# Two transformer blocks on one core: attention map outputs issued in pairs, a gate's silu five units later, and three small reorderings

### What does this kernel compute?

```python
# first block, mixer
o_h = hgrn2_chunkwise(q, kk, zi, logf)                        # 4 heads of 128
o_h = o_h * rsqrt(mean(o_h * o_h) + EPS) * g_h
y_hgrn = o_h * silu(zg)
...
# second block, mixer: 8 plain heads of 64 (MoBA), 4 differential heads of 128
ya = moba_attention(mq, mk, mv, moba_slopes)                  # 8 maps, out (B, 8, S, 64)
a = softmax(q1 k1 + bias) - lam * softmax(q2 k2 + bias)       # 8 maps, 4 outputs
yb = rms_norm_2(a @ v, diff_subln_g) * (1.0 - lam_init)
merged = sigmoid(ga) * (ya @ w_branch_a) + sigmoid(gb) * (yb @ w_branch_b)
x = x + rms_norm_2(merged @ w_out, norm_mix_post_g)
...
x = x + rms_norm_2(f, norm_ffn_post_g)                        # last norm, by token
```

### What was edited?

For the plain maps (m < 8), the output products of two maps are issued together after the odd one's transposes, alternating between the two halves of bank 6's rows. For that, ptm becomes two buffers, ScalarE copies both halves of bank 6 at once, and the counts of the semaphores follow. In the first block, the gate's silu moves from unit 7 to unit 12, so that the HGRN output is normed at its old place and multiplied by the gate later; the load of ScalarE's table moves from unit 8 to 13. The mixer norm's sum over partitions moves from behind unit 0 to behind the first step of unit 1. The first product of the program takes its three parts in another order, and waits for each operand alone. In the last token tile, the first half is scaled by the gain before the tile's two sums are added.

```diff
...
         mhi = at("merged_hi", [P, C, T], F32R, arena + 16 * KB)
         mlo = at("merged_lo", [P, C, T], F32R, arena + 32 * KB)
         pm = [at(f"map_p{s}", [P, 1280], F32, arena + (64 + 5 * s) * KB) for s in range(2)]
-        ptm = at("map_pt", [P, 1280], F32, arena + 74 * KB)
+        ptm = [at(f"map_pt{s}", [P, 1280], F32, arena + (74, 11)[s] * KB) for s in range(2)]
         dist = at("distance", [P, T], F32, arena + 79 * KB)
         bias = [at(f"alibi{s}", [P, T], F32, arena + (81 + 2 * s) * KB) for s in range(2)]
         ysq = at("diff_y_sq", [P, T], F32, arena + 85 * KB)
...
         sums_ready, decay_ready, qk_ready, qk_used = sem("sums_ready"), sem("decay_ready"), sem("qk_ready"), sem("qk_used")
         diag_done = sem("diag_done")
         s32_steps, scores_dve, scores_act = sem("s32_steps"), sem("scores_dve"), sem("scores_act")
-        o_done, o_copied, o_summed, o_rstd, y_steps = sem("o_done"), sem("o_copied"), sem("o_summed"), sem("o_rstd"), sem("y_steps")
+        o_done, o_copied, o_summed, o_rstd, y_steps, y_gated = sem("o_done"), sem("o_copied"), sem("o_summed"), sem("o_rstd"), sem("y_steps"), sem("y_gated")
         y1_hi, y1_ready, pt_zero = sem("y1_hi"), sem("y1_ready"), sem("pt_zero")
 
         qx_ready, sx_done, mx_ready, px_ready, px_norm = sem("qx_ready"), sem("sx_done"), sem("mx_ready"), sem("px_ready"), sem("px_norm")
...
 
                 if f == 0:
 
+                    pe.wait_ge(first_hi, 1)
+                    pe.wait_ge(n_hi_ready, 1)
+                    pe.matmul(bank[0][:, :], whi[0][:, 0:P], nhi[:, 0, :], start=True, stop=False)
+                    pe.wait_ge(first_lo, 1)
+                    pe.matmul(bank[0][:, :], wlo[0][:, 0:P], nhi[:, 0, :], start=False, stop=False)
+                    pe.wait_ge(n_ready, 1)
+                    pe.matmul(bank[0][:, :], whi[0][:, 0:P], nlo[:, 0, :], start=False, stop=False)
                     for k in range(C):
                         pe.wait_ge(n_ready, k + 1)
                         for g in range(2):
+                            if k == 0 and g == 0:
+                                continue
                             if k in (0, 4):
                                 pe.wait_ge(*((w_lo_ready, 1) if k and g else (first_lo, k // 2 + g + 1)))
                             w0 = (g * C + k) * P
...
                 def then(what, *args):
                     return lambda: what(*args)
 
-                hooks = {1: mem_sum} if v == 3 else {}
+                hooks = {1: {0: lambda: sum_over_partitions(S_MIX1)}, 3: {1: mem_sum}}.get(v, {})
                 for h in range(HEADS):
                     if v == 5 + 2 * h:
                         hooks[5] = then(hgrn_first, h)
...
                     if v == MIX1_UNITS:
                         pe.wait_ge(mem_ready, 1)
                     dense(u, pair, mnhi, mnlo, width=MEM, hooks=hooks)
-                if v == 0:
-                    sum_over_partitions(S_MIX1)
                 if v == 2:
                     pe.wait_ge(memt_ready, 4)
                     turn_rstd(7)
...
                     pe.wait_ge(rtok_ready, 2)
                     if m:
                         pe.wait_ge(map_max, 4 * m)
-                if part == 2 and m >= 2:
+                if part == 2 and m >= 3:
                     if m <= 10:
-                        pe.wait_ge(ya_copied, min(m - 1, 8))
+                        pe.wait_ge(ya_copied, max(1, min((m - 1) // 2, 4)))
                     else:
                         pe.wait_ge(yb_sq, (m - 11) // 2 + 1)
                 for i in ((3,), (2, 0), (1,))[part]:
...
                 mm.then_inc(map_turned, 1)
 
             def map_out(m):
+
                 n = m if m < 8 else 8 + (m - 8) // 2
                 pe.wait_ge(map_pt, 3 * n + 3)
                 pe.wait_ge(map_max, 4 * min(m + 2, MAPS))
-
                 pe.wait_ge(*m2_emptied(3 if m < 8 else 11))
                 for j in range(TT):
+                    cols = slice(KEYS_AT[j], KEYS_AT[j] + T - P * j)
                     if m < 8:
-                        lhs, rows = mv[:, j, 64 * m:64 * m + 64], slice(64 * (m % 2), 64 * (m % 2) + 64)
+                        for s, rows in ((0, slice(0, 64)), (1, slice(64, P))):
+                            v0 = 64 * (m - 1 + s)
+                            mm = pe.matmul(bank[6][rows, P * j:T], mv[:, j, v0:v0 + 64], ptm[s][:, cols],
+                                           start=(j == 0), stop=(j == TT - 1))
                     else:
                         h = (m - 8) // 2
-                        lhs, rows = dv[:, j, P * h:P * h + P], slice(0, P)
-                    mm = pe.matmul(bank[6][rows, P * j:T], lhs, ptm[:, KEYS_AT[j]:KEYS_AT[j] + T - P * j],
-                                   start=(j == 0), stop=(j == TT - 1))
+                        mm = pe.matmul(bank[6][:, P * j:T], dv[:, j, P * h:P * h + P], ptm[0][:, cols],
+                                       start=(j == 0), stop=(j == TT - 1))
                 mm.then_inc(av_done, 1)
 
             def map_sum(h):
...
                 if has_out(o):
                     for r in range(3):
                         hooks[3 + r] = (lambda o, r: lambda: map_turn(o, r))(o, r)
+                if has_out(o) and o % 2:
                     hooks[7] = (lambda o: lambda: map_out(o))(o)
                 if has_out(v - 6) and v - 6 >= 8:
                     scores = hooks.get(2)
...
                 if v == 3:
                     act.wait_ge(mem_scaled, C)
                     act.copy(mnhi[:, :, :], memt[:, :, :]).then_inc(mem_hi_ready, 1)
-                if v == 8:
+                if v == 13:
                     act.preload_act_table_set("natural_log_exp_and_others")
                 for h in range(HEADS):
                     if v == 7 + 2 * h:
                         act.wait_ge(o_done, h + 1)
                         if h:
-                            act.wait_ge(y_steps, 2 * h)
+                            act.wait_ge(y_steps, h)
                         act.copy(osb[:, :], bank[7][:, :]).then_inc(o_copied, 1)
                         act.activation(osq[:, :], bank[7][:, :], ACT.Square).then_inc(o_copied, 1)
                 for h in range(HEADS):
...
                         hgrn_decays(h, range(6, LEVELS))
                     if v == 3 + 2 * h:
                         hgrn_decays(h, range(1))
-                if v == 7:
+                if v == 12:
                     for ch in range(HEADS):
                         act.wait_ge(m1_dve, 8 + ch + 1)
                         act.activation(hg[:, ch, :], hg[:, ch, :], ACT.Silu).then_inc(m1_fn, 1)
                 for n, c in y1_order(v):
                     if c < 4:
-                        act.wait_ge(y_steps, 2 * c + 2)
+                        act.wait_ge(y_gated, c + 1)
                     else:
                         act.wait_ge(m1_dve, 20 + c - 4 + 1)
                     src = hq[:, c, :] if c < 4 else cv[:, c - 4, :]
...
 
             def map_copies(m):
                 n = m if m < 8 else 8 + (m - 8) // 2
-                if n:
-                    act.wait_ge(av_done, n)
+                if n >= 2:
+                    act.wait_ge(av_done, m // 2 if m < 8 else n - 4)
                 for r, (lo, hi) in enumerate(((0, 512), (512, 1024), (1024, 1280))):
                     act.wait_ge(map_turned, 3 * n + r + 1)
-                    act.copy(ptm[:, lo:hi], bank[7][:, 0:hi - lo]).then_inc(map_pt, 1)
+                    act.copy(ptm[m % 2 if m < 8 else 0][:, lo:hi], bank[7][:, 0:hi - lo]).then_inc(map_pt, 1)
 
             def map_y(m):
                 if m < 8:
-                    act.wait_ge(av_done, m + 1)
-                    rows = slice(64 * (m % 2), 64 * (m % 2) + 64)
-                    act.copy(mq[rows, m // 2, :], bank[6][rows, :]).then_inc(ya_copied, 1)
+                    act.wait_ge(av_done, m // 2 + 1)
+                    act.copy(mq[:, m // 2, :], bank[6][:, :]).then_inc(ya_copied, 1)
                 else:
                     h = (m - 8) // 2
-                    act.wait_ge(av_done, 8 + h + 1)
+                    act.wait_ge(av_done, 4 + h + 1)
                     if h:
                         act.wait_ge(yb_summed, h)
                     act.copy(dq[:, h, :], bank[6][:, :]).then_inc(yb_copied, 1)
...
                 act.copy(nhi[:, c, :], (mq[:, c, :] if c < 4 else dq[:, c - 4, :])).then_inc(y2_hi, 1)
 
             for v in range(MIX2_UNITS + 2):
-                if has_out(v - 5):
+                if has_out(v - 5) and (v - 5) % 2:
                     map_y(v - 5)
                 if v:
                     split_unit(U_MIX2 + v + 2)
...
                 if has_out(v - 4):
                     map_copies(v - 4)
                 if v == MIX2_UNITS - 2:
-                    act.wait_ge(ya_copied, 8)
+                    act.wait_ge(ya_copied, 4)
                     for c in range(4):
                         act.wait_ge(n_used, 2 * C + c + 1)
                         y2_hi_part(c)
...
```

(33 more changed lines are left out.)

### What does the profiler show before the change?

How to read it: one execution, slowest core, us unless ns; L and a number is a source line. 1 busy time by engine, 2 the same in 40 slices (tenths; PEclk the granted TensorE clock), 3 DMA queues, 4 the chain that set the end, 5 groups by cost and what they waited for, 6 DMA issues and landing times.

```text
span 1881.3 us, 23862 instructions
## 1 busy us (share of the span) xinstructions
PE 1869.5 (99%) x9422; PEld 1538.1 (82%) x9422; DVE 927.4 (49%) x1240; ACT 719.6 (38%) x990; POOL 145.2 (8%) x130
## 2 busy tenths in 40 slices
PE   9999999999999999999999999999999999999998
PEld 7888888887778888888888888777888998888887
DVE  4444431456686555644443227554656474444323
ACT  6223221364534444423222125444665462232222
POOL 0000000124430200200000003000000000000000
PEclk9999999999999999999999999999999999999999
DMA  6343332232214232333332224333332333333222
GB/s 180 89 109 91 89 107 94 90 112 81 69 55 157 71 108 90 92 110 89 90 110 90 89 90 131 108 101 101 106 105 70 90 90 99 101 89 98 104 90 79
DMA packets 214306, 184.18 MB, mean 98 GB/s; under 512 B 7685, under 2 KB 192090, under 8 KB 214234
## 3 DMA queue, kind: packets, MB, share of 16 engines
q1 hardware_dynamic: 213536, 183.13, 31.9%
q10 hardware_dynamic: 698, 0.05, 0.0%
HBM read 172.67 MB, written 2.10 MB: 93 GB/s over the span
## 4 chain that ended last, share of the span: by engine, by line
PE 95%; DVE 2%; ACT 1%; issue 1%; POOL 0%; DVEq 0%; ACTq 0%; POOLq 0%
PE bank L564 26%; PE bank L566 26%; PE bank L565 26%; PE bank L784 6%; PE bank L626 2%; PE bank L628 2%; PE bank L627 2%; PE bank L1082 1%; ACT w_hi L1184 1%; PE bank L1066 1%; PE bank L1052 1%; PE bank L1051 0%; DVE w_lo L1739 0%; PE bank L844 0%; DVE n_lo L1748 0%
## 5 line engine op out<-in xcount | busy, mean ns | idle before, releaser
L1739 DVE TENSOR_TENSOR w_lo<-w_raw,w_hi 128x2048 fp32r<-128x2048 f32 x160 | 368.0, 2300 | 704.5 <-ACT w_hi L1184 704.3
L564 PE MATMUL bank<-n_hi,w_hi 128*128 128x512 f32 (+1 forms) x1792 | 706.4, 394 | 1.5 <-DVE n_lo L1849 1.1
L566 PE MATMUL bank<-n_hi,w_lo 128*128 128x512 f32 (+1 forms) x1792 | 691.6, 386 | 0.0
L565 PE MATMUL bank<-n_lo,w_hi 128*128 128x512 f32 (+1 forms) x1792 | 691.4, 386 | 0.0
L1184 ACT CAST w_hi<-w_raw 128x2048 fp32r<-128x2048 f32 x160 | 305.5, 1909 | 594.3 <-PE bank L566 501.3
L564 PEld LDWEIGHTS bank<-n_hi,w_hi 128*128 128x128 f32 x1792 | 336.7, 188 | 71.3 <-issue 4.4
L566 PEld LDWEIGHTS bank<-n_hi,w_lo 128*128 128x128 f32 x1792 | 336.6, 188 | 68.8
L565 PEld LDWEIGHTS bank<-n_lo,w_hi 128*128 128x128 f32 x1792 | 336.9, 188 | 66.8 <-issue 3.4
L564 PE MATMUL bank<-h_hi,w_hi 128*128 (+1 forms) x352 | 137.1, 390 | 0.2
L566 PE MATMUL bank<-h_hi,w_lo 128*128 (+1 forms) x352 | 137.0, 389 | 0.0
L565 PE MATMUL bank<-h_lo,w_hi 128*128 (+1 forms) x352 | 136.9, 389 | 0.0
(11 more groups left out here) (310 smaller groups left out, 1866.9 us busy)
## 6 DMA issues: line engine op xcount, KB each, us to landing
w_raw<-in_w_in SPq DMA_DIRECT2D x68, 512.0 KB, 4.6
w_raw<-in_ffn_down SPq DMA_DIRECT2D x44, 512.0 KB, 3.9
w_raw<-in_ffn_gate SPq DMA_DIRECT2D x43, 512.0 KB, 4.0
w_raw<-in_ffn_up SPq DMA_DIRECT2D x43, 512.0 KB, 5.2
w_raw<-in_w_gate SPq DMA_DIRECT2D x22, 512.0 KB, 4.0
w_raw<-in_w_up SPq DMA_DIRECT2D x22, 512.0 KB, 5.1
w_raw<-in_w_down SPq DMA_DIRECT2D x22, 512.0 KB, 4.2
w_raw<-in_w_kv_mem SPq DMA_DIRECT2D x16, 512.0 KB, 4.5
```

What stands on the lines that cost most here:

```text
L564: pe.matmul(acc, w_hi, x_hi, start=start, stop=False)
L565: pe.matmul(acc, w_hi, x_lo, start=False, stop=False)
L566: return pe.matmul(acc, w_lo, x_hi, start=False, stop=stop)
L1739: dve.tensor_tensor(wlo[par][:, :], raw[par][:, :], whi[par][:, :].bitcast(F32), ALU.subtract).then_inc(w_lo_ready, 1)
```

### How long did it take before?

| | before |
|---|---|
| median of 3 runs | 1885.31 us |
| profiled execution, its own time | 1883.09 us |
| its span | 1881.3 us |
| TensorE (PE) busy | 1869.5 us, 99% |
| VectorE (DVE) busy | 927.4 us, 49% |
| ScalarE (ACT) busy | 719.6 us, 38% |
| GpSimd (POOL) busy | 145.2 us, 8% |
| DMA | 184.18 MB, mean 98 GB/s |
| chain that ended last | PE 95%, DVE 2%, ACT 1%, issue 1% |
| granted TensorE clock (PEclk), 40 slices | 9 tenths or more in each |

### What was predicted before the run?

TensorE was taken to bound the kernel everywhere; gains of 8.8 + 0.2 + 0.4 + 0.5, less 0.8 us for new waits, made 9.1 us, so 1876.2 us, between 1873.0 and 1882.0 (faster 0.86, within 0.2% 0.11, slower 0.03).

### What happened to the run time?

New time over old: 0.9924, so faster.

The kernel takes 1871.20 us (median of 4 runs, 1870.94 to 1871.33) against 1885.57 us (median of 4, 1883.43 to 1887.05) in the same comparison. The ratio is 0.9924, with a 95% interval from 0.9909 to 0.9940: faster by 0.6 to 0.9%. Later comparisons ran the kernel before 16 times, with a median of 1884.36 us. The profiled executions took 1883.09 and 1871.11 us, with spans of 1881.3 and 1869.3 us, so the traces account for 12.0 us; the profiled execution of before was one of its faster ones.

A forecast was written before the change was run, and what follows sets the result against it.

The forecast's parts named there:

- TensorE sets the time, and only its own time counts: Whole kernel: TensorE bounds it everywhere, busy all 125.0 us of the map stage; only TensorE time removed and end waits count.
- Different column halves run at once: Map stage, plain maps: two heads' matmuls on alternate column halves overlap; a pair takes 2.6 instead of 4.8 us, 8.8 us gained.
- whole overlap: Map stage, a pair of output products: the case that the halves overlap wholly, so a pair takes 2.4 us.
- overlap of neighbours alone: Map stage, a pair of output products: the case that each matmul overlaps only its neighbour, so a pair takes 2.85 us.
- The rival forecast: Map stage: halves writing one bank run in turn, only form changes halved; stays at 1885 us (within 0.2%: chance 0.11).
- 0.8 us for new waits behind the shorter even units: Map stage: new short waits behind the shorter even units, a deduction of 0.8 us from the gain.
- a late softmax: Map stage, part of the rival forecast: a late softmax stalls the odd units, helping keep the time at 1885 us.
- 0.5 us for the silu's move: First block: moving the silu may give 0.5 us of the score product's 1.5 us wait.
- 0.4 us for the norm's sum: Mixer norm: its sum over partitions no longer waits, a gain of 0.4 us.
- 0.2 us at the start: First product: starts when n_hi is there, but the second weight half comes at 9.65 us; gain 0.2 us.
- Nothing from the last tile: Last token tile: reorder gives nothing, since VectorE is busy with the tile before until 1876.30 and the sum waits for it.

### Why the prediction had the direction and the cause right, and the sum too small

The main cause of the measured outcome is that two heads' output products, issued alternately on the two 64-column halves of TensorE, cost the time of one. Two maps took 2.38 us after the change where one took 2.37 us before. With the paired outputs alone the kernel took 1873.67 us against 1884.36 us (ratio 0.9949, interval 0.9934 to 0.9964). Between the two traces they are some five sixths of the gain: 10.15 of 12.0 us.

**TensorE sets the time, and only its own time counts: right.** Its busy time was 99% of the span before and after and fell by 10.4 us, and the span fell by 12.0 us. VectorE's busy time stayed at 927 us.

**Different column halves run at once: right, but undervalued.** The prediction derived the overlap from 640 short score records that ended in half of the time that their columns would need one after another. It then took a pair at 2.6 us, between whole overlap (2.4) and overlap of neighbours alone (2.85, for which it shows no working), and so 8.8 us for four pairs. The whole overlap was the case: the pair lies 2.63 us between dense products, and one map had lain 2.62. The step from the first dense product behind an output is also 0.34 instead of the ordinary 0.23 us, in both traces, and with half as many outputs half of these extra steps go too, which the sum left out. Together the map stage gave 10.15 us, 2.51 from each pair and 0.1 at one transposition. The Trainium skill ("TensorE: Matmul & The Clock Gate", Part 3: Packing small matmuls) says by its span model that packed matmuls take the time of one, plus about 4 ns for each further tile; the trace agrees, with 2.38 against 2.37 us. That the order of issue brings the overlap was shown by a run that issued the even map's four matmuls before the odd map's four and was otherwise the changed kernel: its pair took 3.93 us, and its span was 6.6 us longer than the changed kernel's. The rival forecast, that the halves run in turn because they write one bank, was wrong: they did write one bank, and ran together.

**0.8 us for new waits behind the shorter even units: wrong.** TensorE had no wait in the map stage after the change, busy for 125.0 of 125.0 us. VectorE was busy for 70.6 of these and ScalarE for 64.8, so both had room for the denser stage. Nor did a late softmax stall the odd units. This step failed; no row of the trace before had spoken for such a wait.

**0.5 us for the silu's move: a third of the 1.6 us it gave.** The prediction saw that TensorE waited 1.5 us for score operands and credited a third of it to the silu. All of it was the silu's. At its old place, two table loads of 1.28 us and four silus of 2.2 us in all stood on ScalarE ahead of the copies and decays of the second head, from which VectorE builds those operands. With the silu alone put back to its old place in the changed kernel, both parts of that wait returned, the longer with 1.3 us, and the span was 1.6 us longer. The Trainium skill ("ScalarE: Activation LUTs", What ACT_TABLE_LOAD costs) gives about 1283 ns for a load and, with a drain behind it, about 2.66 us for a switch. The load agrees with the trace's 1.28 us; the drain does not, since the first silu starts 1.29 us behind the load's start (491.08 to 492.37 us), so the measurement decides: a switch cost 1.3 us here.

**0.4 us for the norm's sum: 0.7 us.** The wait of 0.43 us went, and some 0.3 us around it that the row of waits does not show: from the last product ahead of the sum to the second one behind it were 2.01 us before (382.46 to 384.47) and 1.32 us after (384.19 to 385.51).

**0.2 us at the start: about half of it, or less.** The second weight half did hold the second column tile back, as foreseen: TensorE waited 0.19 us for it. From the first n_hi to the first product of that tile passed 2.33 us before (7.58 to 9.91) and 2.21 us after (8.02 to 10.23), which is 0.12 us less; by the next product (10.15 and 10.54) only 0.05 us of that was left. In the profiled execution after, the last tile of tokens landed later, TensorE waited 0.69 us for it, and the first n_hi began 0.44 us later, which took back more than the new order gave. When the first n_hi begins differs from run to run: 7.58 to 8.26 us in six traces.

**Nothing from the last tile: right.** From the start of TensorE's last product to the start of VectorE's last two operations were 2.87 us, before and after. VectorE works without a gap on the tile before, so scaling one half earlier only pushed the sum from before both halves to between them.

So the step that missed is the sizing of the sum: the pairs at the middle of their bounds (8.8 us, measured 10.15), a third of a wait for the silu (0.5, measured 1.6), and a deduction of 0.8 us for new waits, of which none came. With the measured terms the sum is 10.15 + 1.6 + 0.7 + 0.1, about 12.5 us instead of 9.1. Taken from the 1885.3 us that the prediction started from, that gives 1872.8 us. The remaining 1.6 us to 1871.2 us are within the spread of the kernel before, whose runs lie between 1883.1 and 1887.1 us.

### What carries over to other kernels?

When TensorE is full, look for products that use 64 of its 128 columns, and issue the products for different column groups alternately, not one group after the other: here the second half was then free, and the order of issue alone was worth 6.6 us. When an off-path engine has a bulk task with table loads in a latency-bound stretch, see which of its later outputs the bottleneck waits for: here the same work, moved to a stage where nothing waits for it, brought no new wait of TensorE. If the trace shows no row that speaks for a deduction, take none; if a wait has one plausible owner, the whole of it is the first estimate, and a run with that owner alone put back tells.

### What did the runs show of the hardware that was not expected?

The two column halves overlap over all sixteen records, though both write the same bank. The timeline of the weight loads of the first pair after the change: they go two at a time, in step with each other:

```profile
1214.20 0.20 PEld L1088 LDWEIGHTS bank<-map_pt,moba_v 128*64 128x64 f32 x4 [0.35 <-issue]
1214.68 0.14 PEld L1088 LDWEIGHTS bank<-map_pt,moba_v 128*64 128x64 f32 x2 [0.29 <-issue]
1215.11 0.14 PEld L1088 LDWEIGHTS bank<-map_pt,moba_v 128*64 128x64 f32 x2 [0.29 <-issue]
```

Two loads lie within 0.14 us, which is the length of one (137 ns), and the next two follow 0.43 us later, at the pace that one map alone had (loads at 1203.21 and 1203.64 us before). And the change of form is cheap: 0.32 us from a dense product to the first one on a half (1213.88 to 1214.20), where the ordinary step is 0.23 us.
